# A hybrid attention / RWKV-7 / PEER layer on one core: the first stage skewed by one head pair with chunk products on quarters of the array, and the tail's steps at other slots

## What was changed

In the first stage the loop body becomes a round: beside the projection of the next pair and the elementwise work of this one, the transposes and chunk products of the last pair are done. Key sums and bonus sums are apart, with a projection between them. The projections come in the order k, r, v. The zero-padded copy `ar_b` and its four copies on ACT are gone: each chunk product is now one matmul for each head on 64 rows and 64 columns of the array with 128 moving columns, into one bank for each head, where it was one on 128 rows and 64 columns with 256 moving columns. In the tail the slots of the steps of tiles 1 to 3 are others, attention is placed by starting slots, `rep` comes at 9, 17 and 37 in place of 4, 20 and 36, and `rep`, `aw` and the second `g` use other PSUM banks.

```diff
+    ORDER = (1, 0, 2)
+    ROUNDS = KD // 2 - 1
...
-            def chunk_products(m, k):
-                pe.wait_ge(arb_ready, m + 1)
-                for qq in range(2):
-                    for j in range(2):
-                        ...
-                        for c in range(4 * qq + 2 * j, 4 * qq + 2 * j + 2):
-                            dst = bank[4 + j][cb, :].rearrange("p (h n a t) -> p h n a t", h=2, n=2, a=2)
-                            for n, left in enumerate((bet, kap)):
-                                mm = nc.tensor.matmul(dst[:, :, n], left[:, k, t], ar_b[:, :, :, t].rearrange("p a h t -> p h a t"), ...)
+            def chunk_products(m, k, qq):
+                pe.wait_ge(turn_ready, m + 1)
+                for h in range(2):
+                    pe.wait_ge(g_free, m * 4 + 2 * qq + h + 1)
+                for j in range(2):
+                    for n, left in enumerate((bet, kap)):
+                        for par in range(2):
+                            cb = slice(64 * par, 64 * par + 64)
+                            t = slice((4 * qq + 2 * j + par) * CH, (4 * qq + 2 * j + par + 1) * CH)
+                            for h in range(2):
+                                hb = slice(64 * h, 64 * h + 64)
+                                dst = bank[4 + h][cb, j * 256 + n * P:j * 256 + (n + 1) * P].rearrange("p (a t) -> p a t", a=2)
+                                mm = nc.tensor.matmul(dst, left[hb, k, t], ar[hb, k, :, t], start=True, stop=True)
...
-            def step(m, i, k, nxt, i2, k2_):
-                pe.wait_ge(w3_in[k2_], i2 * 80 + 80)
-                project(nxt, i2, k2_, 0)
-                head_sums(m, k)
-                project(nxt, i2, k2_, 1)
-                project(nxt, i2, k2_, 2)
-                turns(m, k)
-                up(nxt, k2_, (0,))
-                chunk_products(m, k)
-                up(nxt, k2_, (1,))
+            def round_of(m, k, last=None, nxt=None, pair=None):
+                if last is not None:
+                    turns(last, 1 - k)
+                    chunk_products(last, 1 - k, 0)
+                key_sums(m, k)
+                if nxt is not None:
+                    pe.wait_ge(w3_in[1 - k], pair * 80 + 80)
+                    project(nxt, 1 - k, 0)
+                if last is not None:
+                    chunk_products(last, 1 - k, 1)
+                bonus_sums(m, k)
+                if nxt is not None:
+                    project(nxt, 1 - k, 1)
+                    up(nxt, 1 - k, (0,))
+                    project(nxt, 1 - k, 2)
+                    up(nxt, 1 - k, (1,))
...
@@ scalar
+            def round_of(m, k, last=None, nxt=None):
+                if last is not None:
+                    evac_turns(last, 1 - k, (0, 1))
+                squares(m, k)
+                if last is not None:
+                    evac_turns(last, 1 - k, (2, 3))
+                norm_root(m, k)
+                exps(m, k)
+                if nxt is not None:
+                    act.wait_ge(dve_done, nxt + 1)
+                    evac_raw(nxt, 1 - k, 0)
+                    evac_raw(nxt, 1 - k, 1)
+                    gate(nxt, 1 - k, 0)
+                    evac_raw(nxt, 1 - k, 2)
+                    gate(nxt, 1 - k, 1)
...
@@ vector: the operands in the order of before, with the last pair's masks between them
+                for n, t in enumerate(ORDER):
+                    ...                       # shifts, kk
+                if last is not None:
+                    masked(last, 1 - k, (0, 1))
+                ...                           # scan, k2, bonin, norm
+                if last is not None:
+                    masked(last, 1 - k, (2, 3))
+                dve.wait_ge(out_free, m + 1)
+                ...                           # ar, bet, kap, kh, bh, bv
...
@@ tail
-    attend = {0: [("as", 0), ("am", 0)], 1: [("ar", 0)]}
-    for i in range(4):
-        attend[2 * i + 2] = [("at", i)] + ([("as", i + 1), ("am", i + 1)] if i < 3 else [])
-        attend[2 * i + 3] = [("aw", i), ("ag", i)] + ([("ar", i + 1)] if i < 3 else [])
-    early = {1: attend, 2: {n - 14: attend[n] for n in attend}}
+    def attend(*starts):
+        steps = {}
+        for i, n in enumerate(starts):
+            for at, which in enumerate(([("as", i), ("am", i)], [("ar", i)], [("at", i)], [("aw", i), ("ag", i)])):
+                steps[n + at] = steps.get(n + at, []) + which
+        return steps
+    early = {1: attend(0, 3, 6, 9), 2: {**attend(-13, -9, 1, 5), **solve_b0}}
...
-    spread = {9: [("y", 1), ("diag", 1)], 10: [("tw", 1)], 11: [("xz", 1)], 12: [("xz_add", 1), ("op", 1)],
-              13: [("st", 0)], 14: [("st_add", 0), ("st", 1)], ...
-              18: [("fin", 0), ("g", 1), ("on", 1), ("out", 0)], ... 22: [("out", 7)], 23: [("res", 0), ("square", 0)], ...
-              36: [("res", 1), ("square", 1)], 37: [("scale", 1)], 38: [("turn", 1), ("gain", 1)], 39: [("xf", 0)], 41: [("qy", 0)], ...
+    spread = {13: [("y", 1), ("diag", 1)], 14: [("tw", 1)], 15: [("xz", 1)], 16: [("xz_add", 1), ("op", 1)],
+              17: [("st", 0), ("st_add", 0)], 18: [("st", 1), ("st_add", 1)], ...
+              24: [("out", 0), ("out", 1)], ... 27: [("out", 6), ("out", 7), ("res", 0), ("square", 0)], ...
+              38: [("co", 2), ("co", 3), ("res", 1), ("square", 1)], 39: [("scale", 1)], 40: [("turn", 1), ("gain", 1)],
+              41: [("xf", 0), ("qy", 0)], ...
...
-        if now % 64 in (4, 20, 36) and now > 4:
+        if now % 64 in (9, 17, 37) and now > 9:
             out_.append((u // 8, "rep", now % 64 // 16 + 1))
...
         if what == "rep" and t > 0 and i < 2:
-            return ((4, 5), (6, 7))[i]
+            return ((5, 6), (4, 7))[i]
...
+        if what == "aw" and i < 3:
+            return (5,)
+        if what == "g" and i == 1:
+            return (4,)
```

More of the change, by code:

```diff
@@ L257, in build @@
     ar = a1("ar", [P, 2, 2, SEQ])
-    ar_b = a1("ar_b", [P, 2, 2, SEQ])
     tok = a1("tok", [P, 2, TT, 4, P])
@@ L308, in loads @@
             def loads(m, k):
-                for t in range(3):
-                    pool.wait_ge(pj_full, m * 3 + t + 1)
+                for n, t in enumerate(ORDER):
+                    pool.wait_ge(pj_full, m * 3 + n + 1)
                     pool.sem_inc(gone_on, 1)
@@ L335, in _, with project @@
                 mm.then_inc(low_mm, 1)
-            def project(m, i, k, t):
-                pe.wait_ge(pj_free, m * 3 + t + 1)
+            def project(m, k, n):
+                pe.wait_ge(pj_free, m * 3 + n + 1)
                 for d in range(KD):
-                    mm = nc.tensor.matmul(bank[(3 * k + t) % 2][:, :], w3[:, k, t, d, :], xnT[:, d, :],
+                    mm = nc.tensor.matmul(bank[(3 * k + n) % 2][:, :], w3[:, k, ORDER[n], d, :], xnT[:, d, :],
                                           start=(d == 0), stop=(d == KD - 1))
@@ L356, in head_sums, with bonus_sums @@
                 nc.tensor.matmul(bank[3][:, :], bones, kk2[:, k, :], start=True, stop=True).then_inc(sb_full, 1)
+            def bonus_sums(m, k):
                 pe.wait_ge(bon_ready, m + 1)
@@ L359, in head_sums @@
                 nc.tensor.matmul(bank[3][:, :], bones, bonin[:, k, :], start=True, stop=True).then_inc(sb_full, 1)
[L361 to L375 removed]
+            def chunk_products(m, k, qq):
+                pe.wait_ge(turn_ready, m + 1)
+                for h in range(2):
+                    pe.wait_ge(g_free, m * 4 + 2 * qq + h + 1)
+                    pe.sem_inc(gone_on, 1)
+                for j in range(2):
[7 more added lines that the diff above has]
+                                mm = nc.tensor.matmul(dst, left[hb, k, t], ar[hb, k, :, t], start=True, stop=True)
+                                if j == 1 and n == 1 and par == 1:
+                                    mm.then_inc(g_full, 1)
             def turns(m, k):
@@ L383, in turns @@
                     mm.then_inc(t_full, 1)
-            def step(m, i, k, nxt, i2, k2_):
-                pe.wait_ge(w3_in[k2_], i2 * 80 + 80)
-                project(nxt, i2, k2_, 0)
-                head_sums(m, k)
-                project(nxt, i2, k2_, 1)
-                project(nxt, i2, k2_, 2)
-                turns(m, k)
-                up(nxt, k2_, (0,))
-                chunk_products(m, k)
-                up(nxt, k2_, (1,))
+            def round_of(m, k, last=None, nxt=None, pair=None):
[14 more added lines that the diff above has]
+                    up(nxt, 1 - k, (1,))
             pe.wait_ge(w3_in[0], 80)
-            for t in range(3):
-                project(0, 0, 0, t)
+            for n in range(3):
+                project(0, 0, n)
             pe.wait_ge(low_done, 3)
             up(0, 0)
[L402 to L406, removed]
+            round_of(0, 0, None, 1, 0)
+            with pe.Fori(0, ROUNDS) as i:
+                round_of(i * 2 + 1, 1, i * 2, i * 2 + 2, i + 1)
+                round_of(i * 2 + 2, 0, i * 2 + 1, i * 2 + 3, i + 1)
+            round_of(KD - 1, 1, KD - 2)
```

(127 more changed lines are left out.)

86 lines of the change are left out of this document (10 added, 76 removed).

## What the kernel has to compute

```python
def rwkv7_time_mix(p, mu, w0, w2, a0, a2, g2, k_k, k_a, r_k, ln_w, ln_b):
    prev = jnp.pad(p, ((0, 0), (1, 0), (0, 0)))[:, :-1]
    p = p + (prev - p) * mu
    r, k, v = p[..., :W], p[..., W:2 * W], p[..., 2 * W:3 * W]
    ...
    w_log = -softplus(-(w0 + tanh(dw) @ w2)) - 0.5
    decay = exp(-exp(w_log))
    a = sigmoid(a0 + da @ a2)
    kk = hs(k * k_k); kk = kk / max(sqrt(sum(kk * kk)), 1e-12)
    k = k * (1.0 + (a - 1.0) * k_a)
    def step(state, inp):                      # scanned over the tokens, per head
        sa = state @ -kk_t
        state = state * w_t + outer(sa, kk_t * a_t) + outer(v_t, k_t)
        return state, state @ r_t
    ...
    bonus = sum(rh * kh * r_k) * vh
    return ((group_norm(o) + bonus) * g)

def hybrid_layer(h, mem, positions, ...):
    proj = rms_norm(h, g_mix) @ w_in
    attn = sliding_window_attention(q, k, v, sinks)
    mixed = gates[..., :D] * attn + gates[..., D:] * rwkv
    h = h + mixed @ w_out
    h = h + memory_cross_attention(rms_norm(h, g_cross), rms_norm(mem, g_mem), ...)
    return h + peer_ffn(rms_norm(h, g_ffn), ...)   # 8 heads x 16 experts a token, gathered
```

## Baseline

| | |
|---|---|
| time, median of three | 2353.55 us |
| profiled execution, own time / span | 2354.47 us / 2352.8 us |
| granted TensorE clock, mean | 0.784 |
| PE / DVE / ACT / POOL busy | 65% / 58% / 37% / 26% |
| moved by DMA | 711.74 MB |
| gathers' queue (q0) | 550.01 MB, 57.9% of 16 engines' span |
| chain that ended last: gathers / weight loads of the tail / PE | 26% / 7% / 18% |

### Profiler output for the unedited kernel

How to read it: one execution, slowest core, us unless ns; L and a number is a source line. 1 busy time by engine, 2 the same in 40 slices (tenths; PEclk the granted TensorE clock), 3 DMA queues, 4 the chain that set the end, 5 groups by cost and what they waited for, 6 DMA issues and landing times.

```text
span 2352.8 us, 26593 instructions
## 1 busy us (share of the span) xinstructions
PE 1521.8 (65%) x8925; PEld 727.8 (31%) x8935; DVE 1360.4 (58%) x2909; ACT 868.5 (37%) x2344; POOL 604.2 (26%) x566
## 2 busy tenths in 40 slices
PE   6888866999477666756665665665566574444443
PEld 3343423544345533323331331432223251000000
DVE  2546465990130257765476765547686656666763
ACT  2333331010242164443464335355434423433332
POOL 1100000110000123433243334324434324444342
PEclk9999978999788878877876777877677786655555
DMA  4334227225722699999999999999999999999996
GB/s 133 101 99 118 72 81 192 72 72 156 303 99 72 230 363 386 394 400 419 402 370 421 377 402 385 420 399 373 421 373 419 402 417 404 413 405 420 414 413 289
DMA packets 192868, 711.74 MB, mean 303 GB/s; under 512 B 47222, under 2 KB 96744, under 8 KB 125032
## 3 DMA queue, kind: packets, MB, share of 16 engines
q0 software_dynamic: 77696, 550.01, 57.9%
q1 hardware_dynamic: 114904, 159.89, 19.5%
q10 hardware_dynamic: 144, 0.26, 0.0%
HBM read 676.56 MB, written 33.55 MB: 302 GB/s over the span
## 4 chain that ended last, share of the span: by engine, by line
DMA 33%; PE 18%; DVE 8%; ACT 6%; issue 5%; POOL 3%; another core or an unknown queue 2%; SPq 0%; ACTq 0%; POOLq 0%; DVEq 0%
DMA slots<-in_peer_uv,expert 26%; DMA wring<-in_w_tail 7%; PE bank L1436 5%; PE bank L1324 3%; POOL slots L1133 3%; DVE slots L1925 2%; PE bank L1299 1%; PE bank L1448 1%; PE bank L1364 1%; ACT cst L1646 1%; ACT gg L1639 1%; DMA sink<-in_attn_sinks 1%; ACT tail L1481 1%; DVE att_s L1725 1%
## 5 line engine op out<-in xcount | busy, mean ns | idle before, releaser
L1133 POOL DMA_INDIRECT slots<-in_peer_uv,expert x512 | 555.0, 1084 | 1254.0 <-PE bank L1436 838.8
L1925 DVE CUSTOM_DVE_ANT_0 slots<-slots,xr 128x1024 f32<-128x1024 f32 x512 | 619.0, 1225 | 432.0 <-DMA slots<-in_peer_uv,expert 421.5
L1436 PE MATMUL bank<-slots,cst 128*32 128x512 f32 x2048 | 397.4, 841 | 397.5 <-ACT cst L1646 397.2
L1634 ACT ACTIVATE gel<-dots 128x2 f32<-128x2 f32 x256 | 51.8, 202 | 563.0 <-DVE dots L1925 560.6
L1436 PEld LDWEIGHTS bank<-slots,cst 128*32 128x32 f32 x2048 | 50.7, 127 | 613.7 <-ACT cst L1646 558.8
L1324 PE MATMUL bank<-tail,wring 128*128 128x128 f32 x1280 | 179.9, 304 | 73.1 <-DMA wring<-in_w_tail 72.2
L1324 PEld LDWEIGHTS bank<-tail,wring 128*128 128x128 f32 x1280 | 169.1, 215 | 106.9 <-issue 76.1
L750 PE MATMUL bank<-xnT,wr 128*128 128x512 f32 x416 | 182.2, 597 | 17.3 <-DMA wr<-in_w_in 17.2
L341 PE MATMUL bank<-xnT,w 128*128 128x512 f32 x384 | 176.3, 618 | 0.0
L1646 ACT ACTIVATE cst<-cst,gg 128x32 f32<-128x32 f32 x512 | 136.8, 313 | 23.8 <-ACT gg L1639 0.4
L1639 ACT ACTIVATE gg<-gel,gate 128x1 f32<-128x1 f32 x512 | 122.8, 287 | 10.3
(11 more groups left out here) (292 smaller groups left out, 2115.9 us busy)
## 6 DMA issues: line engine op xcount, KB each, us to landing
wring<-in_w_tail SPq DMA_DIRECT2D x128, 512.0 KB, 8.7
tail<-solve_dram SPq DMA_DIRECT2D x7, 2304.0 KB, 12.7
w<-in_w_in POOLq DMA_DIRECT2D x24, 512.0 KB, 4.9
wr<-in_w_in SPq DMA_DIRECT2D x5, 2048.0 KB, 8.5
solve_dram<-tok SPq DMA_DIRECT2D x32, 256.0 KB, 2.9
slots<-in_peer_uv,expert POOLq DMA_INDIRECT x512, 12.9
solve_dram<-mats SPq DMA_DIRECT2D x16, 384.0 KB, 3.0
tail<-att_dram SPq DMA_DIRECT2D x4, 1536.0 KB, 14.4
```

The lines of the kernel that those rows point to most:

```text
L1133: pool.indirect_dma_start(slot(n), None, peer_uv, bass.IndirectOffsetOnAxis(ap=expert[:, at:at + 1], axis=0)).then_inc(row_in[n % NS], 16)
L1436: mm = nc.tensor.matmul(bank[f][32 * c:32 * c + 32, :], wdiag[:, at % 4, k, :], slot(2 * at + k)[:, D + f * 512:D + (f + 1) * 512], start= ...
L1634: nc.scalar.activation(gel[:, at % 4, :], dots[:, at % 4, :], ACT.Gelu).then_inc(gel_done, 1)
L1925: nc.vector.tensor_tensor_reduce(u_row, u_row, xr[:, g % 2, :], 1.0, 0.0, ALU.mult, ALU.add, dots[:, at % 4, k:k + 1]).then_inc(dot_done, 1)
```

## Forecast, written ahead of the run

The prediction took PE's order to limit the first stage and the gathers' DMA load to hold the tail, with the middle stage unchanged: 2353.5 - 44 (first stage) - 4 (tail) = 2305 us, range 2291 to 2320.

## Measured

The kernel now needs 3.9% less time.

The changed kernel takes 2263.65 us (median of four, 2257.43 to 2265.92) against 2353.48 us: a ratio of 0.9614, with a 95% interval of 0.9594 to 0.9633. It is 90 us faster where 48 were forecast. The profiled execution took 2265.92 us, its span is 2264.2 us and its mean granted clock 0.791.

What follows compares the result with a forecast made beforehand.

Steps and rivals of the forecast that it cites:

- PE's order limits the first stage, with a wait at the bonus sum and half clock behind it: First stage: of 38.5 us a head pair, PE works 31.3; the other 7 are the wait and half clock, which should go.
- PE waits because DVE delivers the bonus input late: First stage: bonus sum queued ahead of the next pair's second projection; DVE's late input makes PE stand 4.6 to 5.0 us.
- The quarter products cost PE 3 to 4 us a pair, no change from 4.0: First stage's chunk products: twice the instructions at half the columns, so 3 to 4 us, no change.
- Rounds save 44 us, and the ends cost 2: First stage: rounds 1 to 6 save 7.3 us each, 44; first and last rounds net plus 2; last mask near 320.
- The tail can win only the idle 1 to 3% of the DMA engines, and I take 4 us: Tail: gathers hold DMA engines at 0.97 to 0.99 between 860 and 2060, so other slots save only 4 us.
- The way to a slower kernel was a moved step that blocks an in-order queue and frees slots late: Tail: PE blocked on a bank, DMA share down to 0.93, 60 us lost over 1200, giving 2369 us; slower given 0.03.

## Review

### Why the prediction was right in direction and too small

The main cause of the 90 us is twofold, and both parts are shown by runs. The first stage ends 54 us sooner mainly because PE no longer waits, in each head pair, ahead of the bonus sum (37.4 us in all before, 3.3 after): with the changed first stage and the old tail the kernel took 2298.75 us against 2356.88. The tail takes 31 to 35 us less because the attention and cross attention steps no longer hold up the engines that free the gathers' slots: that is the rest, down to 2263.65. The forecast of 2305 us was 41 us too slow. By the landmarks 27 of them lie in the tail (31 gained in place of 4), 10 in the first stage (54 in place of 44) and 3 between the two.

- *PE's order limits the first stage, with a wait at the bonus sum and half clock behind it.* Right as to the place and the cost. Before, PE waited 4.6 to 5.0 us there in six of the eight pairs and then ran some records 0.85 us apart. After, the steady windows have PE busy 154.9 of 160 us at a granted clock of 1.00 (100 to 260 us), where it was 137.5 at 0.95. With the new order but the old padded products, the last mask already starts at 316.8 us in place of 362.9, so the order carries 46 of the 54 us.
- *PE waits because DVE delivers the bonus input late.* Only in part. In the pair looked at, the input was ready at 189.2 us and PE started at 191.14: what it waited for last was the PSUM bank that the bonus sum shares with the key sum, and which ACT's norm held until 190.95. The new order cured both, as it puts a projection between the two sums, so the saving came out all the same; that part was luck. Whether another bank for the bonus sum would have saved the 1.9 us in the old order, no run shows.
- *The quarter products cost PE 3 to 4 us a pair, no change from 4.0.* Wrong: 2.1 us. With the padded form put back into the new order the last mask came 8 us later and the kernel took 2274.32 us. But the gain is there only with the new order: quarters in the old order took 2358.35 us, ratio 1.0012. Both banks are then filled at once, and PE waits up to 1.9 us a pair for the masks (14.8 us in all), with a granted clock of 0.89 in place of 0.95.
- *Rounds save 44 us, and the ends cost 2.* The sum had 44 for the stage, so it left out the 2 that it had just named. Up to the last projection record the stage gained 47.5 us (its start moved from 323.6 to 276.1). The end was mis-signed: from that record to the last mask it took 39.3 us before and 32.5 after. Before, DVE could not begin the last pair's shifts until it had masked the pair ahead of it; in the new order they run beside PE's last projections, which outweighs the added masks. In all 54 in place of 44, so this term was some 10 us too small.
- *The tail can win only the idle 1 to 3% of the DMA engines, and I take 4 us.* Wrong: the tail's saving was 31 to 35 us. This is the step that put the time outside the range of 2291 to 2320. The terms were in the traces: a full stretch reads 1.01 to 1.02 at about 420 GB/s, not 1.00, so windows of 400 us at 0.97 to 0.99 had 2.5 to 5% to give, 30 to 60 us over 1200. The mean also hid that the loss sat in holes of 20 to 40 us at 0.77 to 0.92, which come back at the same place from tile to tile, beside steps that the diff moves. With the whole changed tail the gathers took 1475 us from first to last, with the old one 1506. The Trainium skill (DMA: Bandwidth & Descriptors, Specifications) puts the fabric's ceiling at 435 GB/s. The trace agrees in that its full stretches reach 420 to 424 and stay below that; the windows of 392 to 407 had room.
- *The way to a slower kernel was a moved step that blocks an in-order queue and frees slots late.* That mechanism is real, but it ruled in the kernel before, where attention started a new head pair every two slots (every three or four after). PE made its scores late, DVE waited for them 54 us in all (17 after), and in the hole at 40 us a pair of gathers started every 6.1 us in place of 5.5. Attention's steps back at their old slots cost 17 us by the ratios and 19 by the medians, the cross attention's 12 and 11, the norm and output steps' 6 and 4, gate replication and the banks nothing clear of the noise. Spreading the norm steps, with a second bank for their gate product, gave nothing and may have cost 7 us: with them close together at the new place the kernel took 2255.66 us.

What stays open: what the old place of the norm and output steps costs by itself, as the run that put them back also put them close together; which of the cross attention's moved steps counts; and how much of the new order's 46 us in the first stage each of its parts gives.

### What to carry to other kernels

When a transfer-bound stretch reads 0.98 busy, first find what a full stretch reads and look at windows a few steps long: holes at the same place from tile to tile name the steps to move, and a mean over a tile hides them. Before blaming a long wait, look for it in the faster kernel too. Where an instruction waits for both an input and a bank, find out which comes last before naming the cause. To take such a wait out of an in-order queue, put other work between the instruction that takes the bank and the one that needs it back, here a projection of 7 us; a cheaper instruction elsewhere in the queue gave nothing by itself. Price the end of a skewed loop by the engine that finishes it, not by the work that moved into it.

### What the runs showed of the hardware that was not expected

Matmuls of 64 rows, 64 columns and 128 moving columns in float32, handed out over the four quarters, went at 16 in 1.03 us (64 ns each) with their weight loads, while eight of 128 rows and 64 columns with 256 moving columns took about 2.0. Row-indirect gathers of 8 KB rows, with weight loads beside them, moved 411 GB/s over 400 us, and 420 to 424 in full stretches of 20 us.
